# The first six chunks of a weight stream loaded as three pairs instead of six single loads

### What does this kernel compute?

```python
for l in range(DEPTH):                       # DEPTH = 2
    h = rmsnorm(x, norm_mix[l])
    proj = h @ w_in[l]                       # 1024 x 1280: u (512), q (512), k (128), v (128)
    a = multiscale_pool(u, pool_w[l], pool_scale[l]) @ w_branch_pool[l]
    q, k = rope(q, pos), rope(k, pos)
    b = swa_sink_attention(q, k, v, sinks[l]) @ w_branch_attn[l]
    gates = jax.nn.sigmoid(h @ w_gate[l] + b_gate[l])     # 1024 x 2048
    g_a, g_b = gates[..., :D_MODEL], gates[..., D_MODEL:]
    x = x + (g_a * a + g_b * b) @ w_out[l]
    h2 = rmsnorm(x, norm_ffn[l])
    x = x + (jax.nn.silu(h2 @ w_ffn_gate[l]) * (h2 @ w_ffn_up[l])) @ w_ffn_down[l]   # D_FF = 2816
return rmsnorm(x, norm_final)
```

### What was edited?

The range of chunks that are loaded in pairs begins at chunk 0 instead of chunk 6. Chunks 0 and 1, 2 and 3, 4 and 5 become one load each, with rows of 16 KB in memory; the host lays the stream out by the same list. The last six chunks stay single. `xe` is now issued behind the pair of chunks 0 and 1. Each consumer waits for the load that holds its chunk, so chunk 0 is usable once chunk 1 has landed too.

```diff
-PAIRED = range(6, len(CHUNKS) - 6)
+PAIRED = range(len(CHUNKS) - 6)
 LOADS = [(n,) if n not in PAIRED else (n, n + 1) for n in range(len(CHUNKS)) if n not in PAIRED or n % 2 == 0]
```

### Where does the old version spend its time?

How to read it: one execution, slowest core, us unless ns; L and a number is a source line. 1 busy time by engine, 2 the same in 40 slices (tenths; PEclk the granted TensorE clock), 3 DMA queues, 4 the chain that set the end, 5 groups by cost and what they waited for, 6 DMA issues and landing times.

```text
span 351.0 us, 3814 instructions; the slowest of 8 cores (348.0 to 351.0 us)
## 1 busy us (share of the span) xinstructions
PE 333.9 (95%) x1535; PEld 208.7 (59%) x1535; DVE 159.4 (45%) x182; ACT 146.0 (42%) x168; POOL 26.7 (8%) x61
## 2 busy tenths in 40 slices
PE   7699999999999999999999999999989999999775
PEld 6263378777675888888988886534323333345443
DVE  3322836969968778868877764003020200000001
ACT  3314467766683866766766634114110220111001
POOL 1683020300000000000000000400000000000000
PEclk9898899999888888888888889889987988889999
DMA  7999999999999999999999999999999999999992
GB/s 188 314 350 331 347 343 331 329 345 342 334 336 351 336 340 340 329 355 334 338 340 347 334 339 323 356 351 332 347 340 335 353 338 329 324 318 345 340 340 93
DMA packets 9646, 115.27 MB, mean 328 GB/s; under 512 B 1094, under 2 KB 1350, under 8 KB 2076
## 3 DMA queue, kind: packets, MB, share of 16 engines
q1 hardware_dynamic: 9452, 114.90, 96.7%
q10 hardware_dynamic: 176, 0.13, 0.1%
HBM read 114.76 MB, written 0.26 MB: 328 GB/s over the span
## 4 chain that ended last, share of the span: by engine, by line
PE 81%; DMA 13%; DVE 3%; ACT 2%; issue 1%; SPq 0%; DVEq 0%; ACTq 0%
PE psum L680 20%; PE psum L646 13%; DMA ring<-stream 13%; PE psum L647 12%; PE psum L648 12%; PE psum L669 8%; PE psum L637 3%; PE psum L627 3%; PE psum L738 1%; PE psum L741 1%; DVE ring_lo L1227 1%; ACT w_hi L384 1%; PE psum L1036 1%; PE psum L814 1%; PE psum L872 1%
## 5 line engine op out<-in xcount | busy, mean ns | idle before, releaser
L1227 DVE TENSOR_TENSOR ring_lo<-ring,w_hi 128x2048 fp32r<-128x2048 f32 x47 | 107.6, 2289 | 41.1 <-ACT w_hi L384 40.9
L384 ACT ACTIVATE w_hi<-ring 128x2048 fp32r<-128x2048 f32 x47 | 89.6, 1914 | 43.0 <-PE psum L648 36.5
L680 PE MATMUL psum<-ring,nT 128*64 128x512 f32 (+2 forms) x288 | 64.5, 601 | 0.2 <-DVE nT L1492 0.2
L646 PE MATMUL psum<-w_hi,n_lo 128*128 128x512 f32 (+1 forms) x120 | 50.2, 419 | 0.0
L648 PE MATMUL psum<-w_hi,n_hi 128*128 128x512 f32 (+1 forms) x120 | 48.6, 405 | 0.0
L647 PE MATMUL psum<-ring_lo,n_hi 128*128 128x512 f32 (+1 forms) x120 | 48.6, 405 | 0.0
L680 PEld LDWEIGHTS psum<-ring,nT 128*64 128x64 f32 x288 | 21.3, 148 | 36.5 <-issue 34.7
L669 PE MATMUL psum<-ring,nT 128*128 128x512 f32 (+1 forms) x64 | 29.0, 611 | 3.5 <-DMA ring<-stream 3.5
L646 PEld LDWEIGHTS psum<-w_hi,n_lo 128*128 128x128 f32 x120 | 25.3, 211 | 5.8 <-issue 1.7
L648 PEld LDWEIGHTS psum<-w_hi,n_hi 128*128 128x128 f32 x120 | 25.3, 211 | 4.6
L647 PEld LDWEIGHTS psum<-ring_lo,n_hi 128*128 128x128 f32 x120 | 25.3, 211 | 4.4 <-issue 0.3
(11 more groups left out here) (211 smaller groups left out, 336.8 us busy)
## 6 DMA issues: line engine op xcount, KB each, us to landing
ring<-stream SPq DMA_DIRECT2D x45, 2048.0 KB, 12.4
ring<-stream SPq DMA_DIRECT2D x9, 1024.0 KB, 12.6
ring<-stream SPq DMA_DIRECT2D x3, 1536.0 KB, 9.4
ring<-stream SPq DMA_DIRECT2D x2, 1792.0 KB, 10.7
x<-x_main SPq DMA_DIRECT2D x1, 668.0 KB, 6.0
poolw<-pool_w SPq DMA_DIRECT2D x1, 512.0 KB, 14.1
ring<-stream SPq DMA_DIRECT2D x1, 512.0 KB, 10.8
ring<-stream SPq DMA_DIRECT2D x2, 256.0 KB, 6.5
```

The source lines that it names most:

```text
L384: return nc.scalar.activation(dst, src, ACT.Copy, scale=scale)
L646: nc.tensor.matmul(out, lhs_lo[:, k, :], hi, start=start, stop=False)
L680: mm = nc.tensor.matmul(psum[h * HALF:(h + 1) * HALF, bank, 0:width], lhs(k), w[:, 2 * i + h, :], start=k == k_first, stop=k == k_last)
L1227: nc.vector.tensor_tensor(ring_lo[n % SLOTS][:, 0:WIDTHS[n]], place(n), w_hi[:, j % HI_SLOTS, 0:WIDTHS[n]].bitcast(F32), ALU.subtract).the ...
```

### How long did it take before?

| what | before |
|---|---|
| time, median of 3 executions | 351.7 us (351.69 to 352.03) |
| profiled execution, its own time | 352.75 us |
| its span on the slowest core | 351.0 us (the eight cores: 348.0 to 351.0) |
| PE busy | 333.9 us, 95% of the span |
| DVE, ACT, POOL busy | 159.4, 146.0, 26.7 us |
| moved by DMA | 115.27 MB, mean 328 GB/s; queue 1 (the stream) 96.7% of 16 engines' span |
| TensorE's idle time before L1036 (second layer's last product), ended by the stream | 4.8 us |
| chain that ended last | PE 81%, DMA 13%, DVE 3%, ACT 2%, issue 1% |

### What happened to the run time?

Slower: a run takes 2.2% more time than it did.

The changed kernel took 360.08 us, median of 5 executions (359.14 to 360.81), against 351.77 us before (351.69 to 352.97, also 5): a ratio of 1.0221, with an interval from 1.0171 to 1.0271. That is slower by 2.2%, and above the range that was forecast.

What follows compares the result with a forecast made beforehand. The DMA stream was taken to bound the kernel nearly everywhere. TensorE's start 1.8 us later counted 0 us at the end, with perhaps 0.3 us won early: 351.6 us, 8 times in 10 between 350.5 and 352.9 us.

Steps and rivals of the forecast that it cites:

- those 1.8 us are not in the stream's path: From TensorE's start to the end: its late start is absorbed by end idle time of 4.8 us and the ring, costing 0 us.
- The size of the delay: At TensorE's start on chunk 0: waiting for the whole first pair makes it about 1.8 us later.
- The rival that was named: Nearly full ring: the queue thins out and the whole 1.8 us reach the end, 353.5 us; slower was given 0.26.
- The rate gains nothing from longer rows once the queue is full: From 11 to 33 us: DMA is already at its limit, 344 GB/s, so 16 KB rows win nothing.
- the first 11 us gain a little: First 11 us, at only 197 GB/s: fewer, longer rows may fill the queue sooner, perhaps 0.3 us won.
- TensorE is not starved a second time by the early loads: After the first pair: 8.8 us of TensorE work covers the next pair, landing some 6.1 us later.
- the sum of zero: Whole kernel: the terms add up to 0 us at the end; within 0.2% was given 0.50.

### Why was the prediction wrong?

The prediction said: the stream bounds the kernel; pairing delays TensorE's start by 1.8 us; that start is not in the stream's path, because TensorE idles for the stream at the end and the ring absorbs the delay; so 351.6 us, no change. Measured: 360.08 us, slower by 2.2%.

**The main cause.** On the cores that took longer, TensorE fell so far behind in layer 0 that the ring's 16 slots were all in use. SyncE then waited 45.2 us for TensorE (0.5 us before), the stream fell from 341 to 300 GB/s at 100 to 150 us and from 340 to 320 at 150 to 200 us, and at the end TensorE stood idle for late loads. The change puts its part in at the start: chunk 0 is usable only when its 2 MB pair has landed, so TensorE starts on it at 15.24 us instead of 11.51 us and is 6.2 us late after the plain chunks. A lower granted clock from 40 us on adds the rest, and whether the change brought that too stays open. What the ring absorbs is seen by when TensorE reaches layer 1 (the slowest core of each profiled execution; the wait is SyncE's for TensorE's split products):

| kernel | granted clock, 100 to 150 us | layer 1 reached, us | wait, us | span, us |
|---|---|---|---|---|
| changed, but chunks 0 and 1 single | 1.00 | 194.1 | 0.2 | 350.5 |
| changed | 1.00 | 197.2 | 0.2 | 351.7 |
| before, chip of the result | 0.83 | 209.2 | 0.5 | 351.0 |
| changed, chip of the result | 0.81 | 218.3 | 45.2 | 357.4 |
| before, longer split stage | 1.00 | 222.1 | 41.6 | 360.9 |
| before, longer split stage, late start | 1.00 | 225.3 | 63.9 | 365.2 |
| changed, longer split stage | 1.00 | 226.6 | 74.7 | 364.3 |

Of the 88 cores in the eleven traces (two of the changed kernel), the 60 that reached layer 1 by 211.2 us had spans of 346.3 to 352.5 us, and the 28 that reached it at 216.9 us or later had 355.3 to 365.2 us. So the ring absorbs a TensorE that is 17 us behind the first row at that point, and not one that is 23 us behind. What was shown by changing one thing:

- *The late start, below that limit:* no loss. On a chip that granted about 0.97 of the clock, the changed kernel took 352.99 us, 1.0012 of the kernel before (0.9992 to 1.0033), though it started at 15.56 us. Delaying TensorE alone there, with the loads of before, cost nothing either (0.9989).
- *A slower TensorE, on-time start:* it costs by itself once it passes the limit. With an added matmul in each group of three in the split stage, at the full clock, the kernel before took 362.64 us in place of 352.45 us.
- *The late start on top of that:* it costs. The changed kernel with the same added matmuls took 366.55 us, 3.9 us more. With the loads of before and only TensorE's wait for chunk 1 added, it took 366.05 us (on another chip, 1.0385 against 1.0406 of the kernel before). So it is the start and not the shape of the early loads.

**The step that failed: "those 1.8 us are not in the stream's path".** It was argued from SyncE's hardly waiting for TensorE, from the 4.8 us that TensorE idled for the stream at the end, and from the slots' coming back only 1.8 us later, while another load is under way. The first two are true, but neither is a measure of slack in the middle. A wait of 0.5 us says that slots came free in time, not by how much; and idle time in the last stage can't help a stream that was held up at 100 to 200 us. The traces show that well: at 293 us TensorE was only 0.7 us behind the kernel before, and still ended 6.4 us later, 5.2 us of it in a new wait for the stream. The slack had to be read from the ring and the rates: twelve matmuls of a split chunk take 3.15 us at a granted clock of 0.81 and 2.72 us at 1.00, and the stream brings a chunk in 3.08 us. At 0.81 the ring fills further with every chunk, and the kernel before was already 15.1 us behind the full-clock run at layer 1, near the limit. Where the full clock was granted the step held: a lag of 3.1 us was carried to 255 us and cost nothing.

**The granted clock left out.** In the trace of the kernel before, core 7 had 0.81 from 25 to 40 us, 1.00 from 40 to 80 us, 0.87 to 100 us, and 0.81 again from 110 to 200 us. After the change it had 0.81 from 25 us to 180 us, and all four cores of its die likewise; the other die had 1.00 from 25 to 250 us in the same execution and ended within 350 us. Of the 13.1 us by which core 7's TensorE was late at 137 us, 3.7 us are the start, 2.5 us the plain chunks (granted clock 0.69 on the average from 11 to 33 us, against 0.85), and the other 6.9 us came from 39 to 137 us, mostly where 0.81 stands against 1.00. It made good 4.0 us of it by layer 1, as its clock rose from 180 us on. How the 8.3 us of the result divide was not measured. The 3.9 us above are the price of the late start in a kernel that is over the limit without it; the kernel before on the chip of the result was not, so there the start alone costs less or nothing: 209.2 + 6.2 = 215.4 us, an estimate that falls between 211.2 us, which cost nothing, and 216.9 us, which did. The rest goes with the lower clock between 40 and 100 us, as an inference from these rows and not from a run that changes the clock alone.

The Trainium skill, "TensorE: Matmul & The Clock Gate", section "Part 1: The HAM clock gate", has a peak-current limiter that takes a whole die to 13/16 of the clock once three of its cores run dense matmuls. The 0.81 on all four cores of one die agrees with it. The other die, with the same program and the full clock through the same stage, doesn't, and neither do three other chips at 0.97; the measurement decides, so here the limit is a state that may or may not come.

**The size of the delay.** 1.8 us was forecast, and it was 3.7 us. The estimate let the queue finish the first pair before much of the second had moved. But the pair landed at 15.1 us, 13.9 us after its issue, by when 241 GB/s x 15.1 us = 3,640 KB had been moved, and x and the pair are only 2,780 KB: over 0.8 MB of later loads had come in ahead of its last piece. The Trainium skill, "DMA: Bandwidth & Descriptors", section "Two DMAs through the same engine are not ordered", says that nothing orders DMAs across the 16 engines; the trace agrees in that 0.8 MB. The 2.5 us of slower matmuls behind the longer idle gap were missing altogether: the granted clock was 0.55 from 10 to 15 us and 0.50 from 15 to 20 us, where it had been 0.66 and 1.00.

**The rival that was named** (the queue thins out and the delay reaches the end) had the right mechanism for the cores that took longer. It was priced at 1.8 us and 353.5 us, from a start 1.8 us late; TensorE was 6.2 us late after the plain chunks and 13.1 us at 137 us.

**What held.** The rate gains nothing from longer rows once the queue is full (330 GB/s after, 344 before, from 11 to 33 us), the first 11 us gain a little (239 against 197 GB/s, gone by 16 us), TensorE is not starved a second time by the early loads (no wait for the stream from 16 to 100 us), and where the clock is full the sum of zero is what was measured. That last is no credit to the argument, which had no number for the slack.

**What stays open.** Whether the change itself brings the low clock from 25 us on. On the chip of the result it came in all five executions of the changed kernel, on one die or parts of both, and the five of the kernel before, at 0.87 to 0.91 in their profile, never went over 353 us. But on other chips single executions of the unchanged kernel (two cores at 0.83, 358.5 and 360.6 us), of the changed one (two at 0.84, 362.5 and 364.8 us) and of the changed one with the idle gap filled (two at 0.86, 366 us) had a low clock too. So neither the pairing nor the gap is needed for it; whether they make it likelier was not shown, since no experiment met that chip again.

### What carries over to other kernels?

Where a ring decouples a stream from its consumer, "the queue never waits for the consumer" is not slack: compare the consumer's time for one chunk, at the lowest clock that the trace shows, with the stream's. If it is the longer, the ring fills with every chunk, and once it is full most of a late start is paid at the end (3.9 us for 4.5 us here, and nothing for 3.1 us where it was not full). Keep the first load as small as the first use needs, since it also has to finish among everything issued behind it. A change that is neutral at the full clock may not be so on a chip where the clock is low (1.0012 and 1.0221 here), so read the span beside the granted clock of each core before taking one time for the kernel's.

### What did the runs show of the hardware?

The first 2 MB load landed 13.9 us after its issue and a first load of 1 MB after 10.2 us: twice the bytes took 3.7 us longer, as over 0.8 MB of later loads moved ahead of the pair's last piece. Matmuls of 512 columns in the split stage started every 0.227 us at a granted clock of 1.00 and every 0.263 us at 0.81: the step is 16% longer where the clock ratio would make it 23%. The dies of one chip, in one execution of one program, differed in granted clock by 0.975 against 0.878. Chips differed as much for the same unchanged kernel: 0.96 to 0.99 on the eight cores in nearly every execution on three chips, 0.87 to 0.91 in the profile on the one of the result. And it need not be a whole die: in one execution two cores of a die had 0.83 and the other two 0.90.
